# A hybrid decoder layer on one core: opening by row pairs, delta rule in chunks of 128 tokens, gate scatters paced by the gelus

### What is the reference?

```python
h = rms_norm(x, pre_mix_gain) * (1.0 + scale_m) + shift_m
proj = h @ w_in                     # qa, ka, va | q, k, v | z | b, a
# delta rule in chunks of C tokens, per head; g is the running sum of the log decay
L = where(strict, einsum("id,jd->ij", k_beta, k) * decay, 0)
u, w = solve(I + L, [v_beta, k_beta * exp(g)])       # unit lower triangular, C x C
for each chunk:
    v_new = u - w @ state
    o = (q * exp(g)) @ state + qk @ v_new
    state = state * exp(g_last) + (k * exp(g_last - g)).T @ v_new
x = x + gate_m * rms_norm(concat(attention, delta_rule) @ w_out, post_mix_gain)
# experts
idx, gates = product_key_top16(h2 @ w_query, sub_keys)     # 128 experts a token
act = gelu(einsum("pd,ped->pe", h2, expert_down[idx]))
y = einsum("pe,ped->pd", gates * act, expert_up[idx])
x = x + gate_f * rms_norm(y, post_ffn_gain)
```

### What was edited?

Opening: natural tiles are taken in pairs, va and z of the same 256 rows; half of the norm goes to VectorE, the eight transposes stand together in eight banks, VectorE subtracts the first eight weight tiles, ten small matmuls run ahead of the transposes. Delta rule: chunks of 128 in place of 64, so four scan steps in place of eight; the inverse of two 64-blocks is joined by two further products. Scatters: every third scatter waits for a count of gelus; SyncE stores the last four activations ahead of its wait on the scatters.

```diff
 QK = 64
-CH = 64
+CH = 128
 NCH = SEQ // CH
+CJ = 64
...
 SGROUP = 8
+PER_TILE = 3
+FIRST_PACED = 14
 LAST = 2
+WARM = 10
 FINISH = (3, 0, 1, 2)
...
                 load_mod(m)
-                if m in (7, 9, 11, 13):
-                    load_raw((m - 7) // 2, in_tiles[(m - 7) // 2])
+                if m % 4 == 3:
+                    for n in (m // 2 - 1, m // 2):
+                        load_raw(n, in_tiles[4 * (n % 2) + n // 2])
             for dst, src in [(mrow[:, 0:48], conv_col),
...
-            for n in range(4, T_OUT):
+            for n in range(T_KQ, T_OUT):
+                for m in range(2 * n, min(2 * n + 2, 24)):
+                    load_mod(m)
                 load_raw(n, in_tiles[n])
-                for m in range(2 * n + 8, min(2 * n + 10, 24)):
-                    load_mod(m)
...
             down_tiles(8, N_TILES - 12)
             sp.wait_ge(s_idx, 1)
+            for t in range(N_TILES - 4, N_TILES):
+                sp.wait_ge(s_act, t + 1)
+                dq(act_dram[t], aout[:, t % 2, :]).then_inc(s_ast[t % 2], 16)
+                if t < N_TILES - 2:
+                    load_raw(T_DOWN + t + AHEAD, expert_tiles[t + AHEAD])
             for r in range(2):
                 sp.wait_ge(s_sct[r], 8 * PICKS * NG)
             for r in range(2):
-                sp.wait_ge(s_ast[r], 16 * 4)
+                sp.wait_ge(s_ast[r], 16 * (N_TILES // 2))
             for r in range(RAW):
                 gates_in(r, r)
-            down_tiles(N_TILES - 4, 4)
-
-            for r in range(2):
-                sp.wait_ge(s_ast[r], 16 * (N_TILES // 2))
+            for n in range(N_TILES - 2 + AHEAD, N_TILES + AHEAD):
+                load_raw(T_DOWN + n, expert_tiles[n])
 
...
 
-            lows(0, T_OUT)
+            pool.wait_ge(s_lo, T_KQ)
...
@@ -648,6 +658,9 @@
                     q = (b * PICKS + k) // SGROUP
                     if k % SGROUP == 0 and q >= 2:
                         pool.wait_ge(s_sct[q % 2], 16 * SGROUP * (q // 2))
+                    pace = FIRST_PACED + (b * PICKS + k) // PER_TILE
+                    if (b * PICKS + k) % PER_TILE == 0 and pace <= N_TILES - 3:
+                        pool.wait_ge(s_act, pace)
                     g.indirect_dma_start(
                         out=gate_cells,
                         out_offset=bass.IndirectOffsetOnAxis(ap=idx_cell[:, b, k:k + 1], axis=0),
...
+            act.wait_ge(s_pool, 1)
+            sc.activation(rx[:, 0:1], eps_t, ACT.Sqrt)
             act.wait_ge(s_x, 16 * NB)
-            for b in range(NB):
+            for b in range(2):
                 sc.activation(qkvT[:, 0:2, :], xn[:, b, :].rearrange("p (a n) -> p a n", a=2),
                               ACT.Square, accum_out=ssq[:, b:b + 1]).then_inc(s_ssq, 1)
...
-            act.wait_ge(s_msq, 1)
-            sc.activation(rstd, rstd, ACT.Sqrt).then_inc(s_rt, 1)
+            act.wait_ge(s_xsd, 2)
+            sc.activation(rstd, ssq, ACT.Sqrt, scale=1.0 / D, bias=eps_t).then_inc(s_rt, 1)
             act.wait_ge(s_rst, 1)
-            for b in range(NB):
+            for b in range(2):
                 last = sc.mul(xn[:, b, :], xn[:, b, :], rstd[:, b:b + 1])
             last.then_inc(s_xs, 1)
...
+            def x_copied(k):
+                act.wait_ge(s_xT, k + 1)
+                sc.copy(qkvT[:, k, :], bank[k][:]).then_inc(s_xcp, 1)
+
+            def h_made(k):
+                act.wait_ge(s_cols, k // 2 + 1)
+                if k >= 4:
+                    act.wait_ge(s_hlo, k - 3)
+                if k < 2:
+                    act.wait_ge(s_xT, k + 1)
+                else:
+                    act.wait_ge(s_xcp, k - 1)
+                sc.activation(wk[:, k % 4, :], bank[k][:] if k < 2 else qkvT[:, k, :], ACT.Identity,
+                              bias=bcol[:, 0, k:k + 1], scale=acol[:, 0, k:k + 1]).then_inc(s_hf, 1)
+                act.wait_ge(s_hf, k + 1)
...
+            hi(0)
+            x_copied(2)
+            x_copied(3)
             act.wait_ge(s_c, 16 * 3)
+            act.wait_ge(s_xij, 1)
+            h_made(0)
+            h_made(1)
+            hi(1)
+            for k in range(4, KD):
+                x_copied(k)
             sc.copy(baw_hi[:], baw[:]).then_inc(s_bas, 1)
-            act.wait_ge(s_xij, 1)
+            hi(2)
+            h_made(2)
+            h_made(3)
+            hi(3)
+            for q in range(2, 4):
+                h_made(2 * q)
+                h_made(2 * q + 1)
+                hi(2 * q)
+                hi(2 * q + 1)
...
-            for k in range(1, 6):
-                for t in range(NB):
-                    n = (k - 1) * NB + t
-                    act.wait_ge(s_pp, n + 1)
-                    if k > 1:
-                        act.wait_ge(s_tt, n - NB + 1)
+            for n in range(6 * NB):
+                t = n % NB
+                act.wait_ge(s_pp, n + 1)
+                if n >= NB:
+                    act.wait_ge(s_tt, n - NB + 1)
+                if n < 5 * NB:
                     sc.copy(PM[:, t, :], bank[t % 2][:]).then_inc(s_pc, 1)
-                    if n in V_STEPS:
-                        silu_v(V_STEPS.index(n))
-                    if 2 <= n < 4 * NB + 2:
-                        m = n - 2
-                        act.wait_ge(s_tr, m + 1)
-                        sc.copy(TT[:, m % NB, :], bank[4 + m % 2][:]).then_inc(s_tc, 1)
+                else:
+                    sc.copy(PM[CJ:P, t, 0:H * CJ], bank[t % 2][CJ:P, 0:H * CJ]).then_inc(s_pc, 1)
...
+                if 2 <= n < 5 * NB + 2:
+                    m = n - 2
+                    act.wait_ge(s_tr, m + 1)
+                    sc.copy(TT[:, m % NB, :], bank[4 + m % 2][:]).then_inc(s_tc, 1)
...
             for c in range(NCH):
-                t = c // 2
-                r = slice(CH * (c % 2), CH * (c % 2) + CH)
                 act.wait_ge(s_qkv, c + 1)
-                sc.copy(onat[r, t, 512:1024], bank[2 + c % 2][r, :]).then_inc(s_oc, 1)
-                if c % 2:
-                    act.wait_ge(s_oc, c + 1)
-                    head_squares(t, H).then_inc(s_osq, 1)
-                if c == 1:
...
+            pe.wait_ge(s_ssq, 1)
+            for _ in range(WARM):
+                mm(bank[0][:, 0:P], ident[:], ident[:], start=True, stop=True)
             pe.wait_ge(s_xs, 1)
-
-            def x_transposes(k):
-                if k >= 2:
-                    pe.wait_ge(s_hf, k - 1)
+            pe.wait_ge(s_xsd, 3)
+            for k in range(KD):
                 for b in range(NB):
-                    last = nc.tensor.transpose(bank[6 + k % 2][:, b * P:(b + 1) * P],
+                    last = nc.tensor.transpose(bank[k][:, b * P:(b + 1) * P],
                                                xn[:, b, k * P:(k + 1) * P], ident[:])
                 last.then_inc(s_xT, 1)
...
-            for n in range(T_VA, T_KQ):
+            for n in range(T_KQ):
                 split_wait(n)
-                if n < T_Z:
-                    pe.wait_ge(s_hlo, 2 * n + 2)
-                natural_tile(n % SPLIT, n % 4, bank[0:4] if n < T_Z else bank[4:8])
+                pe.wait_ge(s_hlo, n // 2 * 2 + 2)
                 if n < 2:
-                    x_transposes(2 * n + 4)
-                    x_transposes(2 * n + 5)
+                    pe.wait_ge(s_xcp, (2, 6)[n])
+                natural_tile(n % SPLIT, n // 2, bank[4:8] if n % 2 else bank[0:4])
...
+            def join_p(t):
+                n = 5 * NB + t
+                pe.wait_ge(s_tm, 4 * NB + t + 1)
+                pe.wait_ge(s_pc, n - 1)
+                for h in range(H):
+                    last = mm(bank[t % 2][CJ:P, h * CJ:(h + 1) * CJ], LT[:, t, h * HD + CJ:(h + 1) * HD],
+                              Tm[:, t, h * HD:h * HD + CJ], start=True, stop=True)
+                last.then_inc(s_pp, 1)
+
+            def join_t(t):
+                pe.wait_ge(s_pc, 5 * NB + t + 1)
+                pe.wait_ge(s_tc, 4 * NB + t + 1)
+                if t < 2:
+                    pe.wait_ge(s_tm, 5 * NB + t - 1)
+                else:
+                    pe.wait_ge(s_td, NB + t - 1)
+                for h in range(H):
+                    last = mm(bank[2 + t % 2][0:CJ, h * CJ:(h + 1) * CJ], PM[CJ:P, t, h * CJ:(h + 1) * CJ],
+                              TT[CJ:P, t, h * HD + CJ:(h + 1) * HD], start=True, stop=True)
+                last.then_inc(s_tt, 1)
+
+            for n in range(6 * NB + 1):
                 if n < 5 * NB:
                     level_p(n)
-                if n >= 1:
+                elif n < 6 * NB:
+                    join_p(n - 5 * NB)
+                if 1 <= n <= 5 * NB:
                     level_t(n - 1)
-                if 2 <= n < 4 * NB + 2:
+                elif n > 5 * NB:
+                    join_t(n - 5 * NB - 1)
+                if 2 <= n < 5 * NB + 2:
                     t_transposes(n - 2)
...
-                    mm(bank[2 + c % 2][r, hs(h)], qkvT[:, h, tok], state[:, hs(h)], start=(h == 0),
```

(216 more changed lines are left out.)

### What did one profiled run look like?

The page is one execution under the profiler, slowest core; times in us unless marked ns, Lnnn a source line. Parts: engine busy times, 40 slices in busy tenths (PEclk is TensorE's granted clock), DMA queues, the critical chain, the costliest instruction groups (busy, mean ns, idle before and its releaser), DMA issues.

```text
span 1772.6 us, 25709 instructions
## 1 busy us (share of the span) xinstructions
PE 1691.7 (95%) x7966; PEld 1402.1 (79%) x7966; DVE 1244.6 (70%) x3048; ACT 700.6 (40%) x1039; POOL 928.3 (52%) x726
## 2 busy tenths in 40 slices
PE   3999969986999999999999999999999999999997
PEld 3777759865888888888888888888888888888886
DVE  7447886466117999899899722222788888888886
ACT  5343654434223443433444433332333333333333
POOL 2333301234331057777777877770667676777630
PEclk9999989998999999999999999999999999999999
DMA  8522195143323644444444444456899999999993
GB/s 313 195 78 72 60 407 198 72 171 115 119 84 125 237 145 148 146 145 147 143 143 145 147 149 147 143 171 244 311 349 361 360 371 382 340 389 348 387 337 146
DMA packets 149363, 376.21 MB, mean 212 GB/s; under 512 B 32048, under 2 KB 64944, under 8 KB 146096
## 3 DMA queue, kind: packets, MB, share of 16 engines
q1 hardware_dynamic: 114480, 308.04, 49.2%
q0 software_dynamic: 34816, 67.41, 10.6%
HBM read 312.25 MB, written 63.11 MB: 212 GB/s over the span
## 4 chain that ended last, share of the span: by engine, by line
PE 91%; DVE 5%; ACT 2%; issue 1%; DVEq 1%; ACTq 0%
PE bank L1047 16%; PE bank L1048 16%; PE bank L1049 16%; PE bank L1437 10%; PE bank L1433 10%; PE bank L1435 10%; PE bank L1060 2%; PE bank L1061 2%; PE bank L1062 2%; PE bank L1248 1%; PE bank L1269 1%; PE bank L1393 1%; PE bank L1120 0%; PE bank L1139 0%; PE bank L1282 0%
## 5 line engine op out<-in xcount | busy, mean ns | idle before, releaser
L651 POOL DMA_INDIRECT gate_scratch<-merged,idx_cell x384 | 431.7, 1124 | 209.8 <-issue 122.2
L1047 PE MATMUL bank<-act_hi,whi 128*128 128x512 f32 x1312 | 514.2, 392 | 0.5 <-DVE act_lo L1535 0.4
L1048 PE MATMUL bank<-act_lo,whi 128*128 128x512 f32 x1312 | 510.9, 389 | 0.0
L1049 PE MATMUL bank<-act_hi,wlo 128*128 128x512 f32 x1312 | 510.8, 389 | 0.0
L1903 DVE TENSOR_TENSOR wlo<-raw,whi 128x1024 fp32r<-128x1024 f32 x254 | 309.9, 1220 | 180.4 <-ACT whi L961 178.6
L1433 PE MATMUL bank<-whi,chi 128*128 128x512 f32 x768 | 298.8, 389 | 0.0
L1435 PE MATMUL bank<-wlo,chi 128*128 128x512 f32 x768 | 298.8, 389 | 0.0
L1437 PE MATMUL bank<-whi,clo 128*128 128x512 f32 x768 | 298.8, 389 | 0.0
L1047 PEld LDWEIGHTS bank<-act_hi,whi 128*128 128x128 f32 x1312 | 246.7, 188 | 51.7 <-DVE act_lo L1535 1.1
L1049 PEld LDWEIGHTS bank<-act_hi,wlo 128*128 128x128 f32 x1312 | 246.4, 188 | 51.6
L1048 PEld LDWEIGHTS bank<-act_lo,whi 128*128 128x128 f32 x1312 | 246.5, 188 | 50.0
(11 more groups left out here) (305 smaller groups left out, 1859.6 us busy)
## 6 DMA issues: line engine op xcount, KB each, us to landing
raw<-in_expert_tiles SPq DMA_DIRECT2D x256, 512.0 KB, 3.9
act_scratch<-aout SPq DMA_DIRECT2D x128, 256.0 KB, 2.1
gate_scratch<-zeros SPq DMA_DIRECT2D x24, 1024.0 KB, 22.1
a_in<-act_scratch SPq DMA_DIRECT2D x128, 192.0 KB, 6.6
g_in<-gate_scratch SPq DMA_DIRECT2D x128, 192.0 KB, 6.7
raw<-in_in_tiles SPq DMA_DIRECT2D x28, 512.0 KB, 3.5
modr<-in_mod_tiles SPq DMA_DIRECT2D x16, 512.0 KB, 11.6
modz<-in_mod_tiles SPq DMA_DIRECT2D x16, 512.0 KB, 5.0
```

What stands on the lines that cost most here:

```text
L651: g.indirect_dma_start(out=gate_cells, out_offset=bass.IndirectOffsetOnAxis(ap=idx_cell[:, b, k:k + 1], axis=0), in_=merged[:, b, k:k + 1] ...
L1047: mm(out_bank[:], whi[:, slot, w], act_hi[:, k, :], start=(k == 0), stop=False)
L1048: mm(out_bank[:], whi[:, slot, w], act_lo[:, k, :], start=False, stop=False)
L1049: last = mm(out_bank[:], wlo[:, slot, w], act_hi[:, k, :], start=False, stop=(k == KD - 1))
```

### How fast was the old version?

| | |
|---|---|
| median of three runs | 1772.05 us (1771.16 to 1774.29) |
| profiled execution | 1774.82 us, span 1772.6 us |
| PE (TensorE) busy | 1691.7 us, 95% |
| VectorE / GpSimd / ScalarE busy | 1244.6 / 928.3 / 700.6 us |
| mean granted TensorE clock | 0.984 |
| PE share of the chain that ended last | 91% |

### What happened to the run time?

Run time went up by 3.4%.

| | before | after |
|---|---|---|
| median | 1772.25 us | 1832.16 us |
| ratio after / before | | 1.0336, 95% interval 1.0326 to 1.0347 |
| span of the profiled execution | 1772.6 us | 1831.1 us |
| mean granted TensorE clock | 0.984 | 0.963 |

The change makes the kernel 3.4% slower. One of the nine executions of the changed kernel behind this median took 2222.31 us at a granted clock of 0.74; the ratio leaves it out. The page of the kernel after: PE and its clock in 40 slices of 45.8 us, the shares of the chain that ended last, and the group of the scatters.

What follows compares the result with a forecast made beforehand. The pace of three scatters per gelu was taken as the limit, its leftover scatters delaying up. 1772 + 62 (60 idle, 2 clock) - 18 (opening 10, scan 16, less 8 for the inverse) = 1816; predicted 1815 us, range 1800 to 1828.

Steps and rivals of the forecast that it cites:

- the pace, not GpSimd, becomes the limit, and leaves 51 scatters for the end: End of down phase: three scatters per gelu from gelu 14 leave 51 after gelu 125, taking 65 to 73 us.
- 8 us lie between the last scatter and the first up matmul: Between down and up: landing, gate reads and coefficients after the last scatter, estimated at 8 us.
- the gap of 60 us: Between down and up: TensorE idle 60 us, as up begins near 1301 us instead of 1241.
- the opening is worth about 10 us: Opening: less waiting for scaled rows, between transposes and first projection, and in later gaps; gain about 10 us.
- the joined inverse costs 8 us: Delta rule: the inverse's added level, with its transposes and join products, gives back some 8 us.
- four scan steps in place of eight remove 16 us: Scan: eight steps take 32 us, 4 us each, so four steps remove 16 us.
- about 2 us go at a lower clock: Behind the idle stretch before up: an estimated 2 us lost at a lower granted TensorE clock.
- with no scatters left over only the gains would count, about 1754 us: End of down phase: scatters run far enough ahead that none is left, about 1754 us; faster given 0.05.

### Why was the prediction wrong in size, though right in direction?

The kernel became slower because GpSimd may issue only three gate scatters for each gelu, from gelu 14 on, and so has 51 of 384 left when the last wait is passed at gelu 125. SyncE may not read a gate before all are done. The first up matmul stood 70.2 us idle; with the pace alone taken out it stood 12.6 us and the kernel took 1774.3 us against 1832.2. That is the main cause, worth 58 us. Forecast were 1815 us, in a range of 1800 to 1828.

- **That the pace, not GpSimd, becomes the limit, and leaves 51 scatters for the end.** Right. Ahead of the scatters GpSimd sat idle 219.2 us for gelus. The scatter that gelu 125 let go started at 1211.23 us, the last one ended at 1277.15: 65.9 us for 51, 1.29 each, inside the 65 to 73 us forecast. TensorE stood idle for the last 50.6 of them, where 52 were forecast. With the pace counted from gelu 6, so that 27 are left over, the gap fell to 38.1 us and the time to 1798.6.
- **That 8 us lie between the last scatter and the first up matmul.** This step failed, and with it the gap of 60 us: it measured 19.6. The estimate took the landing of one read. VectorE makes four coefficients ahead of the first low part, so the fourth read counts; and GpSimd goes straight from the last scatter to eight row gathers of 512 KB, and small ones behind them, which move while those reads do. The reads then landed 3.4 to 3.7 us apart. With the gathers held until four coefficients were made, the fourth came 4.4 us behind the first and not 10.7, the 19.6 us shrank to 11.2, and the kernel took 1821.4 us. So the gathers make some 8.4 of the 11.6 us that were missing; the rest goes with the three further coefficients. Before, the row gathers ran while TensorE still had down tiles (from 1186.8 us).
- **That the opening is worth about 10 us.** Right, a little low: the stage behind the first eight weight tiles started 11.5 us earlier, 5.7 of it by the earlier first projection, and the inverse 13.1 us earlier. This and the next two shifts are read from the two traces; opening and delta rule were not run apart.
- **That the joined inverse costs 8 us.** Near: it gave back 6.1 us (shift of -13.1 ahead of the inverse, -7.0 behind it).
- **That four scan steps in place of eight remove 16 us.** Failed: 9.6 us (32.0 to 22.4). It took the mean of 4 us a step for the price of a step, but VectorE has work in the steps besides the scan's own, and with half the steps it came where the chain had to wait for it. In step 0 the state update waited behind the attention heads' mean, and that for ScalarE's squares; in the last step a norm of 2.6 us stood ahead of the new values. VectorE's timeline after:

```profile
324.24 0.69 DVE L1841 TENSOR_TENSOR vnew<-u,bank 128x512 f32<-128x512 f32 x1 [7.99 <-PE bank L1376]
329.05 0.17 DVE L1844 TENSOR_SCALAR gsm<-gsm 128x16 f32<-128x16 f32 x1 [4.12 <-ACT TT L915]
329.14 0.68 DVE L1853 TENSOR_TENSOR state<-vbeta,bank 128x512 f32<-128x512 f32 x1
...
340.37 2.59 DVE L1833 TENSOR_TENSOR onat<-onat,gsm 128x512 f32<-128x512 f32 x1
342.88 0.67 DVE L1841 TENSOR_TENSOR vnew<-u,bank 128x512 f32<-128x512 f32 x1
```

  The state update (L1853) could have followed at about 326, when its products were there; it came at 329.14. Before, the same mean (L1786) stood in the second of eight steps and had nothing to wait for; the state update behind it waited for TensorE alone. VectorE's timeline before:

```profile
336.12 0.17 DVE L1786 TENSOR_SCALAR gsm<-gsm 128x16 f32<-128x16 f32 x1
337.43 0.69 DVE L1795 TENSOR_TENSOR state<-vbeta,bank 128x512 f32<-128x512 f32 x1 [1.13 <-PE bank L1339]
```

  With both pieces moved behind, four steps took 17.3 us, so VectorE's order made 5.1 of the 6.4 us that were missing; a step of 128 tokens then takes 4.3 us, little more than the 4.0 of a step of 64. Of the 16.7 us gained by the output transposes, 2.3 were lost again on the way to the key scores: 14.4 us reached the down phase, not 18.
- **That about 2 us go at a lower clock.** Right, though the forecast named no row for it: 2.6 us. The windows after (busy time by engine, then granted clock, DMA share, GB/s), for the wait for scatters, the reads and the first up matmuls:

```profile
1226.50:1277.20 50.70, 0.14 (x1) 0.00 (x0) 0.00 (x0) 0.60 (x1) 38.64 (x40) 0.54 0.03 6
1277.20:1296.80 19.60, 0.00 (x1) 0.04 (x1) 4.08 (x7) 2.99 (x5) 15.08 (x15) 0.50 0.82 295
1296.80:1303.00 6.20, 6.20 (x16) 4.84 (x17) 3.06 (x4) 0.00 (x0) 4.71 (x5) 0.54 0.85 263
```

  The granted clock stands at 0.54 and 0.50 in the two parts of the idle stretch and at 0.54 behind it, that is at 1.2 GHz for nearly all of it. For the first 13 up matmuls the starts lie 0.427 us apart (0.56 for the first pair), later ones 0.227, and 13 x 0.2 us is the 2.6; the whole stage from the first up matmul to the end of the span is 2.8 us longer than before (534.3 and 531.5). Rows of TensorE's timeline after, at either level:

```profile
1298.64 0.63 PE L1484 MATMUL bank<-wlo,chi 128*128 128x512 f32 x1
1299.07 0.63 PE L1486 MATMUL bank<-whi,clo 128*128 128x512 f32 x1
...
1303.22 0.39 PE L1484 MATMUL bank<-wlo,chi 128*128 128x512 f32 x1
1303.44 0.39 PE L1486 MATMUL bank<-whi,clo 128*128 128x512 f32 x1
```

  The Trainium skill, "TensorE: Matmul & The Clock Gate", section "Wait — 56ns, not 53.3ns?", gives 426.7 ns from start to start for a matmul of 512 columns at the low clock and 215.7 ns at the high one: the trace agrees on the first, and measures 11 ns more on the second. The windows also show the two halves of the gap: the DMA engines at 0.03 while scatters go one by one, at 0.82 once gathers and reads collide.

The sum of the two traces: 70.2 us of gap and 2.6 of clock, less 14.4 gained ahead, is 58.4 of the 58.5 us between the spans. Forecast were 60 and 2 less 18: 44. Of the missing 14 us, 11.6 lie between the last scatter and the first up matmul, less 1.4 by which the scatters ended sooner than forecast; 0.6 are the clock's. The other 3.6 are missing gains: the scan fell short by 6.4 and the stage up to the key scores lost 2.3, while the opening, up to the inverse, gave 3.1 more than forecast and the inverse cost 1.9 less.

One cost was not foreseen at all, and did not show: the change also lets SyncE store all four last activations ahead of its first gate read. With the pace taken out, that order, with ScalarE's to match, stops TensorE 12.6 us and the kernel took 1774.3 us; with the old order put back too, it took 1758.8 us, 0.9% faster than before. The forecast that with no scatters left over only the gains would count, about 1754 us, left this out.

### What carries over to other kernels?

When side work is paced by a main loop, count what is left when the loop ends: items minus rate times the turns that remain, times the price of one item, falls behind the loop as a whole if the next stage needs them all. Price the start of the next stage by the last of the reads that its first step needs, and look what the freed engine starts at that moment on the same DMA engines. And when the number of steps is halved, take out of the price of a step what the other engines do in it, whatever the count.

### What did the runs show of the hardware that was not expected?

- Reads of 384 KB for one up tile landed about 1 us apart when alone (coefficients at 1282.13, 1283.17 and 1284.18 us; the first pair stood 2.4 apart) and 3.4 to 3.7 us apart beside row gathers of 512 KB issued about every 1.27 us. The gathers' own records show nothing of it: 0.94 to 1.23 us each. The Trainium skill, "Perfetto Trace Analysis", section "DMA Instruction — SWDGE (GPSIMD)", says that such a record ends when the descriptors are made, not when the data has moved; the trace agrees: the 128 row gathers' records last 1.36 us on average, while the median time from issue to landing, in us at the end of this line of the DMA view, is 8.1.

```profile
rows<-in_expert_tiles,idx_row POOLq DMA_INDIRECT x128, 8.1
```

- VectorE's norm of the heads took 2.59 us in one place and 0.69 us in another, on the same shape. The long one lies beside a subtraction on GpSimd (339.62 to 345.17 us), and so it is in every trace of this case: the long norms (1.50 to 2.60 us) overlap GpSimd's work, the short ones do not. Beside the same subtraction, VectorE's new values of the same shape, which are read in part from a bank, took 0.67 us. That GpSimd's work causes the difference was not tested.
